# First mixer of a two-layer decoder step: a loop from one head's tail to the next head's levels

### What does this kernel compute?

```python
u, v, bq, bf, bi, bg = jnp.split(h @ w_in, AB_SPLITS, axis=-1)
# A: chunks of 128 positions are mixed by a causal 128x128 matrix per head
vh = layer_norm(gelu(v)); sv = einsum('hts,ncshd->ncthd', tril(w_s), vh) + b_s
a_out = gelu(u) * sv
# B: gated linear recurrence
log_f = jnp.log(lb + (1.0 - lb) * jax.nn.sigmoid(f_pre))
k = (1.0 - lb) * jax.nn.sigmoid(-f_pre)
o, s_new = hgrn2_chunked(jax.nn.silu(heads(bq)), k, heads(bi), log_f, s0)
o = o * lax.rsqrt(jnp.mean(o * o, -1) + RMS_EPS) * b_norm_g
o = o.reshape(N, L, B_WIDTH) * jax.nn.silu(bg)
y = jnp.concatenate([a_out, o], axis=-1) @ w_out
```

### What does the change do?

One iteration of each loop now goes from a head's tail to the end of the next head's levels; the first head's opening and the last head's tail stand outside. Nine products of the next head (x = 0 to 8) are spread over the tail: 0 before the transposes of EX0, 1 after those of V, 2 to 4 after KT by VB, 5 after the mixing, 6 after the outputs, 7 and 8 after the normaliser's sums. ACT reads q and f out of the banks with their function (Silu, two Sigmoids) in place of a copy and a function over the whole. The tiles' order becomes q, f, i, u, v, g. The mixing's bias is added by two fp32r matmuls of 512 columns for each bank, from a rounded row and its rest (bsR), ahead of the four that mix; before there was one fp32 matmul of 128 columns behind each. The outputs are squared from their banks into V's place (VSQ), copied into R, and normalised there by thirds in DVE's levels 2 to 4 of the next head. The square roots go to KT's place (STDB). The load of S0 moves from ahead of the levels to level 3.

```diff
@@ PE @@
+            def tail_pe(h, nxt):
+                def ahead(*xs):
+                    if nxt is not None:
+                        for x in xs:
+                            unit(nxt, x)
+                ahead(0)
                 pe.wait_ge(x_ready, 9 * h + 9)
...
                 turn(EX[0], 3, 5, P, kt_tr)
-                pe.wait_ge(kt_ready, 3 * h + 3)
                 pe.wait_ge(v_act, h + 1)
-                turn(V, 6, 5, 0, v_tr)
+                turn(V, 6, 5, 0, v_tr, (kt_ready, 3 * h + 3))
+                ahead(1)
...
                 last.then_inc(kv_mm, 1)
-                if not last_head:
-                    q_units(h + 1)
+                ahead(2, 3, 4)
                 pe.wait_ge(vt_ready, 2 * h + 2)
-                for m in range(NP):
-                    to = banks[6 + m // 4][:, (m % 4) * P:(m % 4) * P + P]
-                    t.matmul(to, VT[:, m, :], WT[:, bass.ds(h, 1), :].rearrange("p h t -> p (h t)"), start=True, stop=False)
-                    t.matmul(to, ones[0:1, :], bsrow[:, bass.ds(h, 1), :].rearrange("p h t -> p (h t)"), start=False, stop=True)
+                for b in range(2):
+                    for part in range(2):
+                        t.matmul(banks[6 + b][:], onesR[:], bsR[:, part, bass.ds(h, 1), :].to_broadcast([1, 4, P]),
+                                 start=part == 0, stop=False, skip_group_check=True)
+                    for m in range(4 * b, 4 * b + 4):
+                        t.matmul(banks[6 + b][:, (m % 4) * P:(m % 4) * P + P], VT[:, m, :],
+                                 WT[:, bass.ds(h, 1), :].rearrange("p h t -> p (h t)"), start=False, stop=True, skip_group_check=True)
...
+                ahead(5)
...
                 last.then_inc(o_mm, 1)
-                pe.wait_ge(osq, h + 1)
+                ahead(6)
+                pe.wait_ge(osq, 3 * h + 3)
+                pe.wait_ge(o_ev, 3 * h + 3)
                 pe.wait_ge(sst_own, 3 * h + 3)
...
+                if nxt is not None:
+                    ahead(7, 8)
+                    turn_inputs(nxt)
+            for x in range(9):
+                unit(0, x)
+            turn_inputs(0)
+            levels_pe(0)
             with pe.Fori(0, HB - 1) as h:
-                head(h, False)
-            head(HB - 1, True)
+                tail_pe(h, h + 1)
+                levels_pe(h + 1)
+            tail_pe(HB - 1, None)
@@ ACT @@
+            def tail_act(h, nxt):
+                n = 18 * h
+                act.wait_ge(d_ev, n + 18)
                 nc.scalar.activation(V[:], V[:], ACT.Gelu_apprx_tanh).then_inc(v_act, 1)
                 nc.scalar.activation(U[:], U[:], ACT.Gelu_apprx_tanh).then_inc(u_act, 1)
+                if nxt is not None:
+                    take_q(nxt, 0, True)
+                    take_q(nxt, 1, True)
+                act.wait_ge(d_ev, n + 21)
                 nc.scalar.activation(SGG[:], SGG[:], ACT.Silu).then_inc(sg_act, 1)
                 act.wait_ge(v_stat, h + 1)
                 nc.scalar.activation(brs[:], bmv[:, :, 1], ACT.Sqrt, bias=epsln[:]).then_inc(v_std, 1)
+                if nxt is not None:
+                    take_q(nxt, 2, True)
+                    take_f(nxt, 0, True)
+                    take_f(nxt, 1, True)
...
+                if nxt is not None:
+                    take_f(nxt, 2, True)
+                    forget_logs(nxt)
+                    level_exp(nxt, 0)
...
                 act.wait_ge(o_mm, h + 2)
+                for b, c in from_o:
+                    nc.scalar.activation(VSQ[:, c], banks[b][:, 0:c.stop - c.start], ACT.Square).then_inc(osq, 1)
+                for b, c in from_o:
+                    nc.scalar.activation(R[:, bass.ds(h + HB, 1), c].rearrange("p k t -> p (k t)"),
+                                         banks[b][:, 0:c.stop - c.start], ACT.Copy).then_inc(o_ev, 1)
+                if nxt is not None:
+                    act.wait_ge(a_done, h + 1)
+                    copy_out(0, n + 24, U)
                 act.wait_ge(ms_mm, h + 1)
...
@@ DVE @@
+            def front_dve(h):
+                dve.wait_ge(d_ev, 18 * h + 9)
+                v.tensor_scalar(K[:], K[:], lbw[:, bass.ds(h + 28, 1)], None, ALU.mult).then_inc(k_ready, 1)
+                dve.wait_ge(f_ready, h + 1)
+                v.tensor_tensor_scan(G[:], resets[:], G[:], 0.0, ALU.mult, ALU.add).then_inc(g_ready, 1)
+                diff(h, 0)
...
+                    if before is not None and i in (2, 3, 4):
+                        normed(before, i - 2)
...
+            v.tensor_copy(onesR[:], ones[0:1, :])
+            v.tensor_copy(bsR[:, 0], bsrow[:]).then_inc(par_ev, 1)
+            dve.wait_ge(par_ev, 9)
+            v.tensor_tensor(bsR[:, 1], bsrow[:], bsR[:, 0].bitcast(F32), ALU.subtract).then_inc(par_ev, 1)
```

More of the change, by code:

```diff
@@ L221, in hybrid_step @@
             bsS = place(s, "bsS", [1, HB, DEC, DQ])
+            bsR = place(s, "bsR", [1, 2, HB, P], F32R)
+            onesR = place(s, "onesR", [1, P], F32R)
             gainA = place(s, "gainA", [P, HB, P])
@@ L798, in level_exp, with take_q @@
                 nc.scalar.activation(e, e, ACT.Exp).then_inc(exp_ready, 1)
-            with act.Fori(0, HB) as h:
-                n = 18 * h
[L802 to L820, removed]
+            def take_q(h, c, again):
+                act.wait_ge(d_mm, 18 * h + c + 5)
+                if again and c == 0:
+                    act.wait_ge(x_ready, 9 * h - 1)
+                    act.wait_ge(lev_mm, 8 * h)
+                nc.scalar.activation(Q[:, CH[c]], banks[c][:, 0:CW], ACT.Silu).then_inc(d_ev, 1)
@@ new lines, in take_f, with forget_logs @@
+            def take_f(h, c, again):
+                act.wait_ge(d_mm, 18 * h + c + 8)
+                if again and c == 0:
+                    act.wait_ge(x_ready, 9 * h)
+                    act.wait_ge(diff_ready, 8 * h)
+                    act.wait_ge(exp_ready, 11 * h)
+                nc.scalar.activation(K[:, CH[c]], banks[c][:, 0:CW], ACT.Sigmoid, scale=-1.0)
+                nc.scalar.activation(G[:, CH[c]], banks[c][:, 0:CW], ACT.Sigmoid).then_inc(d_ev, 1)
+            def forget_logs(h):
+                act.wait_ge(d_ev, 18 * h + 9)
+                nc.scalar.activation(G[:], G[:], ACT.Ln, scale=lbw[:, bass.ds(h + 28, 1)],
+                                     bias=lbw[:, bass.ds(h + 24, 1)]).then_inc(f_ready, 1)
@@ L857, in _ @@
                 act.dma_start(s0o_v[:, bass.ds(h, 1)].rearrange("k h n v -> k (h n) v"), S0[:]).then_inc(ab_out, 16)
+                if nxt is not None:
+                    copy_out(1, n + 24, U)
+                    copy_out(2, n + 24, U)
+            for c in range(3):
+                take_q(0, c, False)
+            for c in range(3):
+                take_f(0, c, False)
+            forget_logs(0)
+            level_exp(0, 0)
+            for c in range(3):
+                copy_out(c, 6, U)
+            levels_act(0)
+            with act.Fori(0, HB - 1) as h:
+                tail_act(h, h + 1)
+                levels_act(h + 1)
+            tail_act(HB - 1, None)
             act.wait_ge(b_done, HB + 1)
@@ new lines, in open_levels, with normed @@
+                dve.wait_ge(d_ev, 18 * h + 6)
+                dve.wait_ge(k_ready, h + 1)
+                decayed(h, 0)
+            def normed(h, c):
+                o = R[:, bass.ds(h + HB, 1), CH[c]].rearrange("p k t -> p (k t)")
+                dve.wait_ge(rms_std, 3 * h + c + 2)
+                v.reciprocal(STDB[:, CH[c]], STDB[:, CH[c]]).then_inc(o_own, 1)
+                dve.wait_ge(o_own, 6 * h + 2 * c + 1)
+                v.scalar_tensor_tensor(out=o, in0=o, scalar=lbp[:, 12:13], in1=STDB[:, CH[c]], op0=ALU.mult,
+                                       op1=ALU.mult).then_inc(o_own, 1)
+                dve.wait_ge(o_own, 6 * h + 2 * c + 2)
+                dve.wait_ge(sg_act, h + 1)
+                last = v.tensor_tensor(o, o, SGG[:, CH[c]], ALU.mult)
+                if c == 2:
+                    last.then_inc(b_done, 1)
@@ L1289, in _ @@
                     v.tensor_tensor(s4, s4, banks[3 + b][:], ALU.add).then_inc(sst_own, 1)
[L1291 to L1299 removed]
+                if nxt is not None:
+                    open_levels(nxt)
+            front_dve(0)
+            open_levels(0)
+            levels_dve(0, None)
+            with dve.Fori(0, HB - 1) as h:
+                tail_dve(h, h + 1)
+                levels_dve(h + 1, h)
+            tail_dve(HB - 1, None)
+            for c in range(3):
+                normed(HB - 1, c)
             for c in range(3):
@@ L1592, in scores, with turn @@
                 last.then_inc(lev_mm, 1)
-            def turn(src, b0, b2, o2, done):
+            def turn(src, b0, b2, o2, done, last_after=None):
                 for n in range(NP):
```

113 lines of the change are left out of this document (51 added, 62 removed).

### What did one profiled run look like?

How to read it: one execution, slowest core, us unless ns; L and a number is a source line. 1 busy time by engine, 2 the same in 40 slices (tenths; PEclk the granted TensorE clock), 3 DMA queues, 4 the chain that set the end, 5 groups by cost and what they waited for, 6 DMA issues and landing times.

```text
span 3395.0 us, 52961 instructions
## 1 busy us (share of the span) xinstructions
PE 3057.9 (90%) x20104; PEld 2848.2 (84%) x20104; DVE 1599.7 (47%) x2132; ACT 1015.1 (30%) x1954; POOL 1186.0 (35%) x836
## 2 busy tenths in 40 slices
PE   7888897789999999997888999888789999999997
PEld 6887886779999999996677777776688999999996
DVE  3554545672232221336666767667673232221236
ACT  3232322131100100105667767667423100100102
POOL 4211211213333333431455555455322333333430
PEclk9987987899999999998899999999899999999998
DMA  3010110023434434321344444444211111111111
GB/s 99 27 36 26 37 32 20 25 81 118 147 112 147 138 124 135 123 95 51 115 117 120 119 117 116 128 119 113 59 43 32 47 40 46 47 44 43 43 39 56
DMA packets 380989, 269.39 MB, mean 79 GB/s; under 512 B 12452, under 2 KB 376689, under 8 KB 378804
## 3 DMA queue, kind: packets, MB, share of 16 engines
q1 hardware_dynamic: 371764, 263.03, 25.7%
q10 hardware_dynamic: 9088, 4.52, 0.5%
HBM read 243.71 MB, written 82.51 MB: 96 GB/s over the span
## 4 chain that ended last, share of the span: by engine, by line
PE 76%; DVE 9%; ACT 5%; issue 4%; POOL 3%; DMA 2%; SPq 1%; ACTq 0%; DVEq 0%; POOLq 0%
PE bank L1576 56%; PE bank L1692 5%; POOL E L747 2%; PE bank L1589 2%; PE bank L1766 2%; DVE L L1355 2%; PE bank L1786 1%; DMA PK<-k_by_sample 1%; PE bank L1707 1%; PE bank L1756 1%; ACT R L1034 1%; PE bank L1799 1%; DVE STD L1457 1%; DVE R L1462 1%; DVE HL L1520 1%
## 5 line engine op out<-in xcount | busy, mean ns | idle before, releaser
L1576 PE MATMUL bank<-XH,WH 128*128 128x352 f32 x2688 | 880.9, 328 | 42.7 <-DVE XL L1473 22.1
L683 POOL TENSOR_TENSOR WH<-RAW,zero 128x1024 fp32r<-128x1024 f32 (+1 forms) x170 | 317.1, 1865 | 1653.0 <-PE bank L1576 1651.7
L1576 PE MATMUL bank<-XH,WL 128*128 128x352 f32 x2688 | 869.1, 323 | 0.0
L1576 PE MATMUL bank<-XL,WH 128*128 128x352 f32 x2688 | 868.2, 323 | 0.0
L1576 PEld LDWEIGHTS bank<-XH,WH 128*128 128x128 f32 x2688 | 510.9, 190 | 51.3 <-issue 27.4
L1576 PE MATMUL bank<-HH,WH 128*128 128x352 f32 x1440 | 474.8, 330 | 59.0 <-DVE HL L1520 32.3
L1576 PEld LDWEIGHTS bank<-XH,WL 128*128 128x128 f32 x2688 | 511.8, 190 | 0.2
L1576 PEld LDWEIGHTS bank<-XL,WH 128*128 128x128 f32 x2688 | 510.1, 190 | 0.0
L1576 PE MATMUL bank<-HH,WL 128*128 128x352 f32 x1440 | 470.7, 327 | 0.0
L1576 PE MATMUL bank<-HL,WH 128*128 128x352 f32 x1440 | 470.3, 327 | 0.0
L686 POOL TENSOR_TENSOR WL<-RAW,WH 128x1024 fp32r<-128x1024 f32 (+1 forms) x170 | 416.5, 2450 | 13.4
(11 more groups left out here) (274 smaller groups left out, 4360.2 us busy)
## 6 DMA issues: line engine op xcount, KB each, us to landing
k_by_sample<-in_cache_k_dram SPq DMA_DIRECT2D x64, 512.0 KB, 4.9
v_by_sample<-in_cache_v_dram SPq DMA_DIRECT2D x64, 512.0 KB, 5.7
PK<-k_by_sample SPq DMA_DIRECT2D x128, 256.0 KB, 2.9
PV<-v_by_sample SPq DMA_DIRECT2D x128, 256.0 KB, 4.4
RAW<-in_ffn_w_gate_dram SPq DMA_DIRECT2D x44, 512.0 KB, 3.8
RAW<-in_ffn_w_up_dram SPq DMA_DIRECT2D x44, 512.0 KB, 3.8
RAW<-in_ffn_w_down_dram SPq DMA_DIRECT2D x32, 512.0 KB, 4.0
RAW<-in_ab_w_in_dram SPq DMA_DIRECT2D x24, 512.0 KB, 3.7
```

Source lines behind the costliest of these rows:

```text
L683: nc.gpsimd.tensor_tensor(WH[slot][:, 0:kb, :], RAW[slot][:, 0:kb, :], zero[:].to_broadcast([P, kb, P]), ALU.add).then_inc(w_split, 1)
L1576: last = t.matmul(to[:, 0:CW], w[slot][:, k, :], x[:, k, CH[c]], start=n == 0, stop=n == 3 * kb - 1)
```

### How fast was the old version?

| | |
|---|---|
| median of 3 runs | 3396.16 us (3391.99 to 3398.97) |
| the profiled execution | 3396.74 us, span 3395.0 us |
| mean granted clock of PE | 0.942 |
| PE busy | 3057.9 us, 90% of the span |
| DVE, POOL, ACT busy | 47%, 35%, 30% |
| first mixer's four heads | the first 620 us of the span |

### What did the forecast say?

PE, busy in 90% of the span, bounds the kernel; only waits and half-speed stretches can be won. Three periods save 78.3, the last head 14.0, the start costs 1.5: 90.8 less, 3305 us, range 3290 to 3330.

### What happened to the run time?

The changed kernel takes 3298.53 us (median; 3296.12 to 3302.88) against 3397.38 before on the same chip (3391.99 to 3398.97). 3305 was forecast, with 3290 to 3330. The profiled execution took 3296.12, its span 3294.4, 100.6 less than the profiled one before; 90.8 was forecast.

The account below looks back on a forecast made before the run.

Parts of the forecast that it names:

- The period's work: One head's tail with the next head's levels: PE's work at full clock sums to 104.3 us.
- The waits left: Per period, waits and half clock left: levels 3.6, POOL collision 2.2, normaliser 0.9, U's turn 0.7, clock 1.8; sum 9.2 us.
- The levels' slack: DVE's levels 2 to 4: 3.9 us beside PE's 5.9; a normalising third of 3.2 makes 7.1, costing 3.6 a period.
- The last head: Last head's tail: 14.0 us saved, from V's transposes 7.9 and mixing 5.8 earlier, and normalising by thirds 0.3.
- The start: Before PE's first product: DVE's three added operations cost 1.5 us, bounds 0 and 2.1.
- Rival 1: The clock falls in the tail; KT by VB and product 1 behind the turns run at half speed: 3318 us, chance 0.17.
- its rule: Transposes do not count as a busy PE for the clock gate, so turns at the tail's head would lower the clock.
- Rival 2: The gate chain binds: POOL's split behind product 5 collides with DVE twice a period, 2.2 each; 3318 to 3320, chance 0.15.
- Rival 3: Better than the sum: full clock throughout and no collision on the path, 3293 us and less, chance 0.10.
- Rivals 4 and 5: Rival 4: interleaving breaks PE's dense runs and tails keep half clock; slower than before, at most 3464, chance 0.02.
- Rival 5: Moved products wait for banks or weights, so only the exponentials' and last head's gain remain: about 3360 us, chance 0.04.
- The table load: ACT's gate chain: load with activation kept at 1.29 us; the skill's 2.66 would add 8 in all, giving 3313.

Follow-up runs that it names:

- the held operation: Changed kernel with normalising thirds behind the next head's first decayed level, U's turn behind product 9, POOL's second split operation held until level 2's masked copy: 3276.75 us.
- the grouped run: Changed kernel with the earlier kernel's 16 mixing matmuls, the eight of 128 rows first and the eight of one row behind them: 3303.41 us.

### Why was the prediction right, point by point?

- **The period's work.** PE was busy 105.0 in the first period, for a sum of 104.3. Inside it two terms were off and cancel in part: the mixing takes 4.1 with its small pairs, not 3.4 (the 512-column bias matmul 0.33, the mixing one 0.27, for 0.23 and 0.22), and KT by VB 1.95, not 2.4.
- **The waits left.** 9.2 was forecast, 5.5 measured (110.48 less 105.00): this is the term that was mis-sized, and the period of 111 to 117 that was to show the forecast right was just undercut (110.5) in two of three. The levels cost 4.5, where 3.6 and 2.2 for POOL's collision stood; the normaliser 0, for 0.9; the turn of U 0.64, for 0.7; the clock 0 in two periods and 1.3 in one (product 6, behind the outputs), for 1.8. That the levels came under their 5.8 was luck: the collision with POOL came, but beside a reciprocal, which it does not delay, and cost 0.5. Three periods together came 8 better than forecast.
- **The levels' slack.** "3.9 beside PE's 5.9" gives the right rate of 7.1 a level (7.2 measured), but reads as 2 us of slack for anything, and there is none: DVE's 3.9 starts when a score set ends and has a product of 3.84 to hide under. A third behind the masked copy runs beside the next score set (it ends at 204.66 and the score set at 203.31, and the 1.3 between them is exposed); a delay ahead of the copy is exposed in full, as the 2.2 shows.
- **The last head.** 15.0 for 14.0. V's turns start 3.1 behind the last product, not 10.8, as said; the mixing gave 5.0 of 5.8; the half clock of the turns, which the sum left out, gave 0.9.
- **The start.** 0.7 for 1.5, within the spread, and 0.8 more in the first head's levels (clock 0.85 from 100 to 110, 1.00 before).
- **Rival 1 and its rule.** Behind two turns without a wait, V's took 1.04 and the window over all of them stands at 1.00: the clock did not fall. By the rule of the Trainium skill (TensorE: Matmul & The Clock Gate, Part 4: PE-mode transpose) it could have fallen there; the trace does not show it, with turns that last 2.3 between products. But "products have held 1.00 wherever they are dense", which stood against this rival, is not so: product 6 of the second tail is dense and fell to 0.50.
- **Rival 2** did not bind (no wait ahead of the normaliser), but its collision came. POOL's operation (from 170.67) held up DVE's scan, 3.37 for the 2.36 of the earlier trace rows:

```profile
172.22 3.37 DVE L1255 TENSOR_TENSOR_SCAN G<-resets,G 128x1056 f32<-128x1056 f32 x1 [1.06 <-ACT G L820]
```

So ACT's chain took 11.7 from product 5's end, not 10.5, and its last copy ended at 180.21, 0.1 ahead of the normaliser's start. That the cover held was luck.
- **Rival 3**, 3293 and less, is what the change lacked: its collision and its half-speed stretches are what the held operation then took away. **Rivals 4 and 5**: no product waited for a bank, and the half-speed stretches of the second period, in product 6 and behind the levels' longest wait, are under 4 us each. Rival 5's price was too high: with the products back in their places the time is 3318, not 3360, since the mixing and other parts keep their gain.
- **The table load.** The longer figure of the Trainium skill (ScalarE: Activation LUTs, What ACT_TABLE_LOAD costs) gave 3313 as an estimate. The trace of the changed kernel has 1.30 from a load of the gate chain to its function (169.62 to 170.92), and the measurement is below both sums.

### What carries over to other kernels?

Price a change stage by stage, and then ask of each stage what runs beside it on the other engines. Here two exponentials moved by one place (9 us a head) and a split held back by 4 us brought more than their own length, since each got out of a neighbour's way and kept PE from a stall and the half clock behind it. Slack inside a loop of two engines is measured from the event that starts each one's share, not from the difference of their busy times. And a change's name need not be its gain: undo one part at a time before saying what it was.

### What did the runs show of the hardware?

- PE's clock fell from 1.00 to 0.51 while PE was busy throughout, behind sixteen alternating matmuls of 128 and one row at 0.42 each, in three tails of three; with the same matmuls grouped (0.24 each) in one of three. It fell behind the outputs too, in one tail of three of the changed kernel (0.50 from 288 to 291) and in all three of the grouped run. No run here shows what decides between these.
- POOL's split of 2.4 delays some of DVE's operations and not others: differences 0.69 to 2.87, the scaled product 0.58 to 1.15 (up to 2.50 with one third left in level 3), K's product 1.25 to 3.42, the scan 2.36 to 3.37; a reciprocal keeps its 2.34. The Trainium skill (SBUF — State Buffer, Who interferes with whom) has a DVE instruction with two inputs in SBUF contend with a GpSimd instruction that reads SBUF, and one with at most one input there, outside the 2-port modes, not. The traces agree: the delayed ones read two operands, the reciprocal one.
